# Router and expert stage of a hybrid layer: routing done tile by tile in the router's stage, later blocks numbered during the first experts, gates applied as diagonal matrices in the last stage

**Profiler page.** How to read it: one execution, slowest core, us unless ns; L and a number is a source line. 1 busy time by engine, 2 the same in 40 slices (tenths; PEclk the granted TensorE clock), 3 DMA queues, 4 the chain that set the end, 5 groups by cost and what they waited for, 6 DMA issues and landing times.

```text
span 1537.8 us, 21871 instructions
## 1 busy us (share of the span) xinstructions
PE 1258.8 (82%) x7520; PEld 709.8 (46%) x7521; DVE 499.3 (32%) x907; ACT 295.1 (19%) x739; POOL 195.8 (13%) x208
## 2 busy tenths in 40 slices
PE   2999998989999999999983799799797686997700
PEld 1545556667665476666662333244233232333300
DVE  3270034565655233333337111123021121111157
ACT  0112125444444011111120011011111111110100
POOL 1050100000000000000100211011111111110058
PEclk9999999999999999999995799899898897998855
DMA  9321012000003400001085189999999999999372
GB/s 342 114 96 55 0 37 41 1 1 1 1 1 97 178 1 14 28 28 36 20 301 232 58 322 409 400 359 385 364 384 409 381 398 366 383 383 359 111 290 97
DMA packets 88605, 287.71 MB, mean 187 GB/s; under 512 B 16256, under 2 KB 18688, under 8 KB 87424
## 3 DMA queue, kind: packets, MB, share of 16 engines
q1 hardware_dynamic: 74048, 265.76, 45.6%
q0 software_dynamic: 9504, 16.80, 3.0%
q10 hardware_dynamic: 4896, 2.71, 0.6%
HBM read 271.34 MB, written 29.88 MB: 196 GB/s over the span
## 4 chain that ended last, share of the span: by engine, by line
PE 75%; issue 8%; DVE 6%; DMA 3%; ACT 3%; POOL 2%; ACTq 2%; SPq 0%; POOLq 0%; DVEq 0%
PE psS L1615 12%; PE psS L1465 11%; PE psS L1301 7%; PE psS L1676 6%; PE psS L1594 5%; PE psM L1527 4%; PE psS L1356 3%; PE psS L1659 2%; PE psS L1607 2%; PE psT L1577 2%; DMA w_gu<-in_w_gate_up 2%; PE psT L1387 2%; PE psT L1231 2%; PE psM L1413 2%; PE psS L1343 1%
## 5 line engine op out<-in xcount | busy, mean ns | idle before, releaser
L1615 PE MATMUL psS<-w_gu,xgT 128*64 128x512 f32 x832 | 196.7, 623 | 29.2 <-issue 29.1
L523 POOL TENSOR_TENSOR rstd<-var,neghalf 128x1 f32<-128x1 f32 x32 | 46.5, 1453 | 677.2 <-DVE var L850 677.2
L1615 PEld LDWEIGHTS psS<-w_gu,xgT 128*64 128x64 f32 x832 | 61.6, 143 | 148.8 <-issue 148.8
L1465 PE MATMUL psS<-w_o,yT 128*128 128x512 f32 x256 | 115.0, 605 | 3.7 <-DMA w_o<-in_w_o 3.7
L1301 PE MATMUL psS<-hT,w_in_sb 128*128 128x512 f32 x256 | 113.5, 605 | 1.5 <-ACT hT L651 1.5
L1676 PE MATMUL psS<-w_dn,actT 128*64 128x512 f32 x416 | 95.2, 599 | 0.7 <-issue 0.7
L1594 PE MATMUL psS<-w_gu,xgT 128*32 128x256 f32 x1152 | 79.2, 433 | 19.9 <-issue 18.0
L1301 PEld LDWEIGHTS psS<-hT,w_in_sb 128*128 128x128 f32 x256 | 49.4, 194 | 62.9 <-issue 60.9
L1465 PEld LDWEIGHTS psS<-w_o,yT 128*128 128x128 f32 x256 | 48.9, 195 | 61.2 <-issue 61.1
L1387 PE MATMUL psT<-ident,prob 128*128 128x128 f32 (+1 forms) x408 | 60.0, 280 | 15.8 <-ACT probT L734 10.7
L1356 PE MATMUL psS<-kcat,qcat 128*128 128x512 f32 (+3 forms) x192 | 72.8, 506 | 0.0
(11 more groups left out here) (299 smaller groups left out, 1685.4 us busy)
## 6 DMA issues: line engine op xcount, KB each, us to landing
w_gu<-in_w_gate_up SPq DMA_DIRECT2D x66, 2048.0 KB, 24.5
w_dn<-in_w_down SPq DMA_DIRECT2D x33, 2048.0 KB, 19.7
h_scratch<-hring SPq DMA_DIRECT2D x16, 512.0 KB, 3.1
pair<-expert_rows_scratch SPq DMA_DIRECT2D x8, 1024.0 KB, 13.2
hring<-h_scratch SPq DMA_DIRECT2D x12, 512.0 KB, 3.6
hring<-in_x SPq DMA_DIRECT2D x8, 512.0 KB, 8.9
w_in_sb<-in_w_in SPq DMA_DIRECT2D x1, 2560.0 KB, 25.0
w_mk_sb<-in_w_mk SPq DMA_DIRECT2D x1, 2048.0 KB, 15.8
```

Of the source, the lines that this page charges most:

```text
L523: nc.gpsimd.tensor_tensor(rstd[:, n:n + 1], var[:, n:n + 1], neghalf[:, 0:1], ALU.pow).then_inc(rstd_ready, 1)
L1465: ins = mm(bank(4 + c), stationary(k), weights(k, slice(c * 512, (c + 1) * 512)), start=(k == 0), stop=(k == steps - 1))
L1615: ins = mm(bank(2 + c)[c * HALF_P:(c + 1) * HALF_P, :], xgT[s][:, k, 0:HALF_P], w_gu[w][:, k, c * 512:(c + 1) * 512], start=(k == 0), stop ...
```

**Timings so far.**

| quantity | value |
|---|---|
| time, median of 3 (lowest to highest) | 1537.44 us (1537.41 to 1541.56) |
| profiled execution: its time, its span | 1539.6 us, 1537.8 us |
| busy in the span: PE, DVE, ACT, POOL | 1258.8, 499.3, 295.1, 195.8 us |
| loads of `w_gu` and `w_dn` | 66 and 33 of 2048 KB each |
| 880 to 1420 us, in 20 us stretches and longer: DMA share | 0.67 in the first, then 0.85 to 1.03 |
| granted clock, last 37 us | 0.50 |

**Reference program.**

```python
def hierarchical_moe(h, w_group, b_group, w_expert, b_expert, w_gate_up, w_down):
    ...
    group_probs = jax.nn.softmax((xt @ w_group).astype(jnp.float32) + b_group.astype(jnp.float32), axis=-1)
    g_prob, g_idx = lax.top_k(group_probs, 1)
    expert_logits = ((xt @ w_expert).astype(jnp.float32) + b_expert.astype(jnp.float32)).reshape(T, N_GROUPS, EXPERTS_PER_GROUP)
    sel = jnp.take_along_axis(expert_logits, jnp.broadcast_to(g_idx[:, :, None], (T, 1, EXPERTS_PER_GROUP)), axis=1)[:, 0]
    e_prob, e_local = lax.top_k(jax.nn.softmax(sel, axis=-1), TOP_K)
    e_prob = e_prob / jnp.sum(e_prob, -1, keepdims=True)
    gates = g_prob * e_prob
    expert_idx = g_idx * EXPERTS_PER_GROUP + e_local
    ...
    def expert_block(args):
        xb, e = args
        gate, up = jnp.split(xb @ w_gate_up[e], 2, axis=-1)
        return (jax.nn.silu(gate) * up) @ w_down[e]
    ...
    out = jax.ops.segment_sum(ys * row_w[:, None].astype(ys.dtype), row_tok, num_segments=T)
```

**Change tried.** Each tile's routing (choice of experts, one-hots, rank inside the expert, marks for the row table) is done in the router's own stage, one or two steps behind its logits, by VectorE and small matmuls that share the logits' PSUM bank. Behind the last tile only that tile's part and the count of rows of each expert are left; the table of items 0 to 31 is then complete. The later blocks (items 32 and up) are numbered by VectorE and TensorE between experts 0 to 2. The gates are no longer applied to each expert's rows: they become 16 diagonal matrices, and in the last stage TensorE sums both rows of a token with them in PSUM. There, the scaling by the inverse deviation moves from VectorE to ScalarE, and one addition leaves GpSimd. The loops of the engines run over the first 32 items without comparing with the number of items, and TensorE's loop starts at item 2.

```diff
@@ -483,16 +492,31 @@
                 sp.wait_ge(st_h2[j], 32)
             load_down(2, 2)
 
+            def reload(s, e, read_gate_up, read_down):
+                sp.wait_ge(gu_full, read_gate_up)
+                load_gate_up(s, e)
+                sp.wait_ge(y_full, read_down)
+                load_down(s, e)
+
+            with sp.Fori(1, N_EXP // 3) as r:
+                for s in range(3):
+                    reload(s, r * 3 + s, r * 3 + (s - 2), r * 6 + (2 * s - 4))
+            for i in range(N_EXP // 3 * 3, N_EXP):
+                reload(i % 3, i, i - 2, 2 * i - 4)
+
             sp.wait_ge(items_ready, 1)
             n_items = sp.value_load(n_items_t[0:1, 0:1], min_val=N_EXP, max_val=MAX_ITEMS)
-            with sp.Fori(1, MAX_ITEMS // 3) as r:
-                for s in range(3):
-                    with sp.If(r * 3 + s < n_items):
-                        e = sp.value_load(item_exp[0:1, bass.ds(r * 3 + s, 1)], min_val=0, max_val=N_EXP - 1)
-                        sp.wait_ge(gu_full, r * 3 + (s - 2))
-                        load_gate_up(s, e)
-                        sp.wait_ge(y_full, r * 6 + (2 * s - 4))
...
+                    e = sp.value_load(item_exp[0:1, bass.ds(i, 1)], min_val=0, max_val=N_EXP - 1)
+                    reload((N_EXP + t) % 3, e, r * 3 + (N_EXP + t - 2), r * 6 + 2 * (N_EXP + t - 2))
+                    if t < 2:
+                        reload_more(r, t + 1)
+
+            with sp.Fori(0, -(-MORE // 3)) as r:
+                reload_more(r, 0)
 
             sp.wait_ge(gu_full, n_items)
...
             for s in range(2):
                 gather(s, s + 4, 2)
                 scatter(s, 0)
-            with pool.Fori(1, MAX_ITEMS // 2) as r:
+            with pool.Fori(1, N_EXP // 2 - 2) as r:
+                for s in range(2):
+                    gather(s, r * 2 + (s + 4), r + 2)
+                    places(s, r * 2 + s, r)
+                    scatter(s, r)
+            pool.wait_ge(items_ready, 1)
+            pool.wait_ge(more_ready, 1)
+            n_items = pool.value_load(n_items_t[0:1, 0:1], min_val=N_EXP, max_val=MAX_ITEMS)
+            with pool.Fori(N_EXP // 2 - 2, MAX_ITEMS // 2) as r:
...
 
-            for t in range(NT + 2):
+            for t in range(NT + 1):
                 if t < NT:
-                    pool.wait_ge(first_added, t + 1)
-                    nc.gpsimd.tensor_tensor(h2_at(t), h2_at(t), pair[t][:, 1, :], ALU.add).then_inc(both_added, 1)
-                if 0 <= t - 1 < NT:
-                    rsqrt_of_variance(("out", t - 1))
-                if t - 2 >= 0:
-                    pool.wait_ge(scaled, t - 1)
-                    nc.gpsimd.tensor_tensor(h2_at(t - 2), h2_at(t - 2), gb3[:, 1, :], ALU.add).then_inc(out_ready, 1)
+                    rsqrt_of_variance(("out", t))
+                if t:
+                    pool.wait_ge(scaled, t)
+                    nc.gpsimd.tensor_tensor(h2_at(t - 1), h2_at(t - 1), gb3[:, 1, :], ALU.add).then_inc(out_ready, 1)
 
...
                     actq.wait_ge(r_full, j + 1)
-                    nc.scalar.copy(logits[:, j, :], psN[:, 0:ROUTE]).then_inc(r_ready, 1)
+                    n = ROUTE + N_EXP * min(j, 2)
+                    nc.scalar.copy(routed[:, j % 2, 0:n], psN[:, 0:n]).then_inc(r_ready, 1)
...
+            for t in range(NT):
+                n = LN_NO["out", t]
+                actq.wait_ge(centred, t + 1)
+                actq.wait_ge(rstd_ready, n + 1)
+                nc.scalar.activation(h2_at(t), h2_at(t), ACT.Copy, scale=rstd[:, n:n + 1]).then_inc(scaled, 1)
...
+            ids = lambda n: iotas[:, 0:n]
+
+            def route(j):
+
+                dve.wait_ge(r_ready, j + 1)
+                mine, lg = logits[:, j, :], logits[:, j, 0:N_GROUPS]
+                settle(V.tensor_tensor(mine, routed[:, j % 2, 0:ROUTE], route_b[:, :], ALU.add))
+                settle(V.tensor_reduce(gmax[:, j:j + 1], lg, X, ALU.max))
+                settle(V.scalar_tensor_tensor(gpen[:, :], lg, gmax[:, j:j + 1], ids(N_GROUPS), ALU.is_equal, ALU.mult))
+                settle(V.tensor_reduce(gid[:, :], gpen[:, :], X, ALU.min))
+                settle(V.tensor_scalar(gpen[:, :], ids(N_GROUPS), gid[:, 0:1], MASKED, ALU.not_equal, ALU.mult))
+                settle(V.tensor_tensor(elm[:, :].rearrange("p (g e) -> p g e", g=N_GROUPS),
+                                       mine[:, N_GROUPS:ROUTE].rearrange("p (g e) -> p g e", g=N_GROUPS),
+                                       gpen[:, :].unsqueeze(2).to_broadcast([P, N_GROUPS, PER_GROUP]), ALU.add))
+                for k, top in enumerate((m1, m2)):
+                    best = top[:, j:j + 1]
+                    settle(V.tensor_reduce(best, elm[:, :], X, ALU.max))
+                    settle(V.scalar_tensor_tensor(tmp[:, 0, :], elm[:, :], best, ids(N_EXP), ALU.is_equal, ALU.mult))
+                    settle(V.tensor_reduce(expert_no[:, j, k:k + 1], tmp[:, 0, :], X, ALU.min))
+                    ins = V.tensor_scalar(oh[:, j, k, :], ids(N_EXP), expert_no[:, j, k:k + 1], None, ALU.is_equal)
+                    if k == 0:
+                        settle(ins)
+                        settle(V.scalar_tensor_tensor(elm[:, :], oh[:, j, 0, :], 100 * MASKED, elm[:, :], ALU.mult, ALU.add))
+                    else:
+                        ins.then_inc(oh_ready, 1)
+                        dve.wait_ge(oh_ready, j + 1)
+
+            def count_before(j):
+
+                if j:
+                    settle(V.tensor_tensor(tmp[:, 0, :], oh[:, j, 0, :], oh[:, j, 1, :], ALU.add))
+                    V.tensor_tensor(before[:, j, :], before[:, j - 1, :], tmp[:, 0, :], ALU.add).then_inc(before_ready, 1)
+                else:
+                    V.tensor_tensor(before[:, 0, :], oh[:, 0, 0, :], oh[:, 0, 1, :], ALU.add).then_inc(before_ready, 1)
+                dve.wait_ge(before_ready, j + 1)
+
+            def mark_rows(j, rank):
+
+                settle(V.tensor_tensor(tmp[:, :, :], oh[:, j, :, :], rank.unsqueeze(1).to_broadcast([P, TOP_K, N_EXP]), ALU.mult))
+                settle(V.tensor_reduce(posf[:, j, :], tmp[:, :, :], X, ALU.add))
+                for k in range(TOP_K):
+                    ins = V.tensor_scalar(mark[:, j % 2, k, :], iotas[:, N_EXP:], posf[:, j, k:k + 1], choice_up[:, j, k:k + 1],
+                                          ALU.is_equal, ALU.mult)
+                ins.then_inc(mark_ready, 1)
+
             V.memset(ones[:, :], 1.0)
+
+            def route_step(j):
+                if not 0 <= j < NT:
+                    return
+                if j == 0:
+                    dve.wait_ge(ld_late, 16 * 8)
+                    V.tensor_scalar(choice_up[:, :, :], choice_no[:, :, :], -float(NO_ROW + 1), None, ALU.add)
+                    settle(V.memset(table_acc[:, :], 0.0))
+                route(j)
+                count_before(j)
+                if j:
+                    mark_rows(j - 1, routed[:, j % 2, ROUTE:ROUTE + N_EXP])
+                if j >= 2:
+                    settle(V.tensor_tensor(table_acc[:, :], table_acc[:, :], routed[:, j % 2, ROUTE + N_EXP:ROUTE + 2 * N_EXP], ALU.add))
+
             dve.wait_ge(ld_gb1, 64)
-            for s in range(NT + 3):
+            for s in range(NT + 4):
                 if s < NT:
...
@@ -1002,6 +1106,7 @@
                     V.tensor_tensor(four(om[:, :]), four(psN[:, :]), rinv[:, 0, 0:4].unsqueeze(2).to_broadcast([P, 4, P]),
                                     ALU.mult).then_inc(om_ready, 1)
                     dve.wait_ge(om_ready, j + 1)
+                route_step(s - 4)
...
 
 
-            dve.wait_ge(r_ready, NT)
...
-            for j in range(NT):
-                for k in range(TOP_K):
-                    V.tensor_scalar(mark_row[:, j, k, :], iotas[:, N_EXP:], posf[:, j, k:k + 1], None, ALU.is_equal)
-                    for f, v in enumerate((choice_no, gates)):
-                        ins = V.tensor_scalar(mark_item[:, j, k, f, :], iotas[:, N_EXP:N_EXP + MAX_ITEMS], posd[:, j, k:k + 1],
-                                              v[:, j, k:k + 1], ALU.is_equal, ALU.mult)
-                    ins.then_inc(marks_ready, 1)
...
+            dve.wait_ge(rank_full, 1)
+            mark_rows(NT - 1, psN[:, ROUTE:ROUTE + N_EXP])
+            dve.wait_ge(table_full, 1)
+            settle(V.scalar_tensor_tensor(table[:, 0:N_EXP, 1], psM[:, 0:N_EXP], float(NO_ROW), table_acc[:, :], ALU.add, ALU.add))
+            V.tensor_scalar(table[:, 0:N_EXP, 0], table[:, 0:N_EXP, 1], 1, None, ALU.logical_shift_right).then_inc(table_ready, 1)
+            V.tensor_tensor(eg[:, :, :], logits[:, :, 0:N_GROUPS], gmax[:, :].unsqueeze(2).to_broadcast([P, NT, N_GROUPS]),
+                            ALU.subtract).then_inc(g_exp_in, 1)
             V.tensor_tensor(behind[:, :], m2[:, :], m1[:, :], ALU.subtract).then_inc(g_exp_in, 1)
-            settle(V.tensor_reduce(gprob[:, :], eg[:, :, :], X, ALU.add))
-            settle(V.reciprocal(gprob[:, :], gprob[:, :]))
```

(213 more changed lines are left out.)

273 lines of the change are left out of this document (117 added, 156 removed).

**Estimate beforehand.** The prediction took one chain behind the router (45.5 us of TensorE waiting), then the weight stream, to bound the kernel. Its terms, -27 + 5 - 4 = -26 us, gave 1511 us, range 1502 to 1521.

**Outcome.** Run time went down by 1.0%.

The changed kernel took 1520.69 us (median of 4 executions, 1517.62 to 1525.66), the kernel before 1537.43 us (median of 4, 1532.17 to 1541.56). The ratio is 0.9896 with a 95% interval of 0.9852 to 0.994: 16.7 us less by the medians, where 26 us were forecast. In a later session the ratio was 0.9897 (0.9848 to 0.9946).

The account below looks back on a forecast made before the run.

Parts of the forecast that it names:

- an earlier start of the experts: Between router and expert stages: the first expert starts near 836 us, 27 us earlier, and the whole weight stream moves along.
- a longer router stage: Router steps of tiles 1 to 5: about 22 small matmuls more on TensorE, the limit there, cost 5 us.
- a shorter last stage: Last stage: with matmul sums instead of GpSimd's pace it takes about 47 us against 51.5, minus 4.
- the weight stream covers the numbering of the later blocks: Experts 1 and 2: numbering costs TensorE a few us, which the weight stream hides, so no time is added.
- the time from the last tile's logits to the first expert: Behind the router: 45.5 us before; about 8 us of routing and about 10 of gather and transposes were claimed after.
- the per-tile routing on VectorE: Router stage: about 5 us of VectorE work per tile should fit in idle time behind the softmax division.
- The price of the numbering: Experts 1 and 2: numbering the later blocks takes a few us of TensorE time.
- a tile's period: Last stage: GpSimd's 6.56 us a tile becomes about 4.2 us, for VectorE, GpSimd and TensorE's eight matmul records alike.
- 47 us with the store: New last stage: 7 us for first sums at a low clock, 34 us, and a tail of 7.
- 51.5 us in the forecast: Old last stage: the time taken for it, store included, against which the new one's 47 was set.
- the forecast's 49.1 us: Old last stage: the time read from the first pair to the last addition.
- The feared case: Router steps wait 5 us each for VectorE's routing, last-stage matmuls run at half clock: 1569 us; slower had chance 0.04.

**Why the prediction was wrong.**

The direction was right and the time lies at the edge of the range (1521 us); the gain was 0.64 of the forecast one. The forecast was made of an earlier start of the experts (-27), a longer router stage (+5) and a shorter last stage (-4). One step failed, that the weight stream covers the numbering of the later blocks, and two terms were mis-sized, the router stage and the last stage. The main cause of the time that was measured is the last stage: 13.4 of the 16.7 us.

**The start of the experts: the wait was right, the price too small.** It was forecast that the time from the last tile's logits to the first expert falls from 45.5 us to about 18, and that small matmuls in the router's stage cost 5 us: together 22 us. Measured, that time fell to 20.2 us, the last tile's logits came 7.2 us later, and the first expert started 18.1 us earlier. But the changed kernel was 2.4 us ahead when it entered the stage (the first tile's query was copied at 544.77 us, 547.17 before; the kernels with the same code up to there range from 541.96 to 547.23), so the stage itself cost 9.6 us, and the 18.1 us hold 2.4 us of luck. In the bulk a step of one tile took 37.69 us where it took 36.58 before (query copies at 717.13 and 754.82 us, at 717.96 and 754.54 before), the 1.1 us of its five small matmuls and nothing more: the per-tile routing on VectorE fitted into the 6.3 us in which it had been idle ahead of the softmax, of which 1.0 us is left. These small matmuls cost 3.8 us up to the last such copy (780.31 us). The other 5.8 us came behind it, most of it where TensorE was granted a lower clock: three more small groups took 1.2 us, the weighing of the memory values for the last tile took 3.75 us at a clock of 0.50, against 2.04 us at 1.00 before, and the three small groups of the last tile took 2.1 us at 0.50, instead of 1.1.

**That the weight stream covers the numbering of the later blocks: this step failed.** The prediction read the DMA share of 0.97 and took TensorE for an engine with slack, so that a few us of numbering between the first experts cost nothing. In fact the down weights of an item are asked for when TensorE has finished the down projection three items before, and both the transfer (15.6 us an item) and TensorE's own work take about 16 us (0.5 + 3.7 + 7.0 + 1.0 + 3.6 us for an item of three quarters of a block, by the chain). Neither has much room to catch up, and the steps behind the break stayed at 15.5 to 16.2 us. TensorE's break at item 2 (5.3 us of matmuls, 5.4 us of stops, 0.3 us of waiting, 2.3 us in a group at a lower clock) made the step between two weight requests 27.8 us instead of 15.6, and the lead fell from 17.2 us to 4.4 in that one step. With the marking matmuls issued three times over, TensorE's 13.7 us more moved the next request by 13.6 us and the kernel took 1549.71 us, 29 more; with the numbering taken out of that place, and the items behind it as straight code, the step was 16.5 us. A share near 1.0 over 100 us was no proof of a stream that covers things: between 920 and 930 us the changed kernel's DMA share was 0.46.

**The price of the numbering was also mis-seen.** The prediction counted the matmuls only. Behind them TensorE waits for VectorE to answer and reads the number of items. With six items as straight code and the wait and the read behind them, the step was 21.3 us; with these two put back right behind the numbering it was 26.0 us, though the answer came 0.3 us after the matmuls. The kernel's time didn't show these 4.7 us: 1512.30 us without, 1511.95 with. Our reading is that what TensorE has to do before its next matmul (read registers, decide branches, go on in other code) is otherwise done ahead of time. The kernel with this straight code, which has no jump back at item 8, took 1512.30 us, 8 us less than the changed kernel; there a step of 29.3 us became 19.0. That these stops are the fetching of code is argued, not shown: the profile has them as time in which TensorE waited for nothing it shows. The Trainium skill (Runtime: NRT & Kernel Launch, "Instruction fetch mechanics") says that a taken branch to code outside the current window has to fetch it by DMA before it goes on. The trace agrees as far as it goes: 6.57 us of stop at a jump back (1004.50 us), and no stop over 1.4 us at that item in the two kernels that enter the loop there from straight code.

**The last stage: the mechanism was right, its size was off.** Forecast was 4 us less, measured 13.6 us between the last down projection and the end, and with the last stage alone put back as it was (the gates then left out) the kernel took 1534.04 us, 13.4 more. This is the main cause of the measured outcome: 13.4 of the 16.7 us. The forecast of a tile's period was right (4.2 us, measured 4.07; 6.56 before), and so TensorE, VectorE and ScalarE share what GpSimd had alone. The new stage was forecast at 47 us with the store (its terms, 7, 34 and 7, add up to 48) and took 48.0 from the first sums to the end of the span. That was partly luck: the first sums took 5.4 us instead of 7, the tiles up to the last variance 31.6 instead of 34, and what follows, the store included, 11.0 instead of 7. What was mis-sized is the old stage, 51.5 us in the forecast and 61.0 by the same measure, for two reasons. First, the piece that the chain of waits names first, at 1480.60 us, was read as the first tile. It is the second: the tiles' own lines in the trace of before begin at 1476.8 us.

```profile
...
L1203 DVE SCALAR_TENSOR_TENSOR h_first<-h_first,pair x4: 1218/1224/1954, 1476.8 to 1489.8; 128x1024 f32<-128x1024 f32 x4
...
L1203 DVE SCALAR_TENSOR_TENSOR hring<-hring,pair x4: 2112/2116/2119, 1494.9 to 1514.6; 128x1024 f32<-128x1024 f32 x4
...
L625 POOL TENSOR_TENSOR hring<-hring,gb x4: 2331/2337/2848, 1517.1 to 1529.7; 128x1024 f32<-128x1024 f32 x4
...
```

(L1203 are VectorE's additions of the first row, L625 GpSimd's last additions of the second half of the tiles: shortest, median and longest in ns, first and last start.) Second, the forecast's 49.1 us end at 1529.73 us. That is where the last tile's last addition starts; it ends at 1532.0, and the span at 1537.8, so 51.5 us from 1480.60 reach to the end of that addition and leave the last store out. The difference that was to be forecast is thus 61.0 - 48.0 = 13.0 us, and the first pair came 0.6 us sooner behind the last down projection. The feared case, sums at half clock and TensorE as the limit, didn't come: a tile's eight records took 3.67 us. (Its price was off too: 6.9 us a tile instead of 4.2 are 22 us for eight tiles, not 14.)

**What the balance of errors was.** The start was 4 us worse than forecast, the expert stage gave back 15.4 us (-18.1 to -2.7) where nothing was to be lost, and the last stage was 9.6 us better. That the time came as near as 10 us is luck: errors of 19 and of 9.6 us had opposite signs. Of the 15.4 us, 12.8 are the break at item 2. Over the rest of the stream another 7.4 us were lost, up to item 32's weights, and the last items won 5.7 us. Both kernels stop once in six items, the kernel before at items 6, 12, 18 and 24 and the changed one at 8, 14, 20 and 26; their long steps sum to 104.5 us before (27.5, 28.1, 22.5, 26.4) and to 112.2 after (29.3, 28.3, 28.4, 26.2). Why the latter are longer wasn't isolated.

**What to carry to other kernels.**

A busy share near 1 of the stream and a high share of the engine that releases it can be true together; then what is put between two of the engine's items may not be covered, and the cost is read from the distance between two requests, not from the share. In this case a wait for an answer cost the engine more than the time until the answer came (4.7 us of a step for an answer after 0.3 us, though the kernel's time didn't show it), and the first six items of a loop were faster as straight code (1512 us against 1520.5). When two stages are compared, both have to begin and end at the same events. Of a chain of waits, the first piece with a name need not be the first of its kind: take a stage's start from the timeline or from the tile's own lines.

**What the runs showed of the hardware.**

VectorE's addition of a row to a tile in SBUF took 1.22 us while GpSimd was idle and 2.11 us while GpSimd was adding too. In the changed kernel the same addition has one operand in PSUM and took 1.21 us with GpSimd adding beside it (at 1495.37 us). The Trainium skill (SBUF — State Buffer, "Who interferes with whom") says that VectorE and GpSimd share a pair of ports under an exclusive lock, and that a VectorE instruction with two inputs in SBUF contends with a GpSimd one that reads SBUF. The trace of before agrees: such an addition began at 1508.05 us, GpSimd's, which had begun first, ended at 1509.08, and VectorE's ended 1.08 us after that. The PSUM operand may be a second reason for the shorter last stage beside the moved work; no run takes the two apart.

GpSimd's inverse root of 128 values took about 1.5 us for five of the eight tiles in the last stage before (0.54 us for one and 1.00 for two) and 0.55 us in the last stage after; no run isolates why.
